# Tokens loaded first, the position DFT between modulation units, half of those units on VectorE, and a transposed copy of the tokens made by TensorE

## The edit

The tables and the tokens are loaded ahead of all units, and the transposed tokens are no longer loaded: TensorE transposes the 40 blocks of the tokens, four to a bank, and ScalarE copies each bank out. The eight early modulation units are now four "mod" units (the shift, on TensorE as before) and four "modv" units (the scale, as row sums on VectorE), one after the other in the stream. The position DFT is cut into three pieces which stand ahead of, and between, the first mod units. The function that computes row sums is shared with the later mod2 units.

```diff
--- before.py
+++ after.py
@@ -71,7 +71,8 @@
 
 
 MOD1 = 8
-STREAM = [("mod", i) for i in range(MOD1)]
+MODH = MOD1 // 2
+STREAM = [(name, i) for i in range(MODH) for name in ("modv", "mod")]
 STREAM += [("q", i) for i in range(4)] + [("wkT", i) for i in range(4)]
 
 
@@ -98,7 +99,7 @@
 SPLIT += [("ffn_in", i) for i in range(FFN_IN)] + [("ffn_out", i) for i in range(FFN_OUT)]
 STREAM += SPLIT
 UNIT = {name: n for n, name in enumerate(STREAM)}
-PE_UNITS = [name for name in STREAM if name[0] not in ("mod2", "wk_own") and name not in SPLIT]
+PE_UNITS = [name for name in STREAM if name[0] not in ("modv", "mod2", "wk_own") and name not in SPLIT]
 PE_UNITS += SPLIT[:WOUT] + [("wk_own", 0)] + SPLIT[WOUT:]
 USED = {name: n + 1 for n, name in enumerate(PE_UNITS)}
 COUNT = {}
...
@@ -217,6 +218,7 @@
         den = at("den", [P, DH * T], c_ut)
         rec = at("rec", [P, DH * T], c_ut)
         assert c_ut[0] <= ut_at + 4 * KD * H * T
+        modj_a = at("modj_a", [P, D], [og_at])
         qs = at("qs", [P, 2, KQ, H, TL], [xe_at])
         qs_lo = at("qs_lo", [P, 2, KQ, H, TL], [xe_at], F32R)
 
@@ -314,8 +316,9 @@
         g1_dram = nc.dram_tensor("g1_dram", [2, KD, P], F32, kind="Internal").ap()
         g2_dram = nc.dram_tensor("g2_dram", [2, KD, P], F32, kind="Internal").ap()
 
-        smalls_in, tables_in, xT_in, xo_in, crow_in = (
-            sem(n) for n in ("smalls_in", "tables_in", "xT_in", "xo_in", "crow_in"))
+        smalls_in, tables_in, xo_in, crow_in = (
+            sem(n) for n in ("smalls_in", "tables_in", "xo_in", "crow_in"))
+        xT_done, xT_ok, modv_used = sem("xT_done"), sem("xT_ok"), sem("modv_used")
         c_done = sem("c_done")
         pad_ok, crow_ok, mod2_used, scratch_ok = (sem(n) for n in ("pad_ok", "crow_ok", "mod2_used", "scratch_ok"))
         v_hi_ok, v_lo_ok, hc_hi_ok, hc_lo_ok = (sem(n) for n in ("v_hi_ok", "v_lo_ok", "hc_hi_ok", "hc_lo_ok"))
@@ -374,6 +377,8 @@
                         name, i = STREAM[u - RING]
                         if name == "mod2":
                             sp.wait_ge(mod2_used, i + 1)
+                        elif name == "modv":
+                            sp.wait_ge(modv_used, i + 1)
                         else:
                             sp.wait_ge(unit_done, USED[name, i])
                     name, i = STREAM[u]
@@ -382,17 +387,13 @@
             for g in range(2):
                 sp.dma_start(c2[32 * g:32 * g + 1, :], c_pair[g:g + 1, :]).then_inc(crow_in, 16)
             sp.dma_start(small_sb[:], smalls).then_inc(smalls_in, 16)
-            load_units(0, 6)
-            sp.dma_start(xo[:], x_own).then_inc(xo_in, 16)
-            load_units(6, 8)
             rows_end_at = table_at["e_c"][1]
             sp.dma_start(table_sb[:, 0:rows_end_at], tables[:, 0:rows_end_at]).then_inc(tables_in, 16)
             for s in range(ST):
                 sp.dma_start(xt[:, s, :], x_tok[s]).then_inc(xt_in[s], 16)
-            load_units(8, 11)
-            sp.dma_start(hl[:], xT[:, :, 0:NL]).then_inc(xT_in, 16)
-            sp.dma_start(hc_ctx[:], xT[:, :, NL:NT]).then_inc(xT_in, 16)
-            load_units(11, 16)
+            load_units(0, 5)
+            sp.dma_start(xo[:], x_own).then_inc(xo_in, 16)
+            load_units(5, 16)
             first_ffn = UNIT["ffn_in", 0]
             load_units(16, UNIT["o", 7])
             sp.dma_start(table_sb[:, rows_end_at:table_w], tables[:, rows_end_at:table_w]).then_inc(tables_in, 16)
@@ -489,29 +490,47 @@
             ins.then_inc(c_done, 1)
 
 
+            pe.wait_ge(tables_in, 16)
+            for n in range(2 * ST):
+                x_s, x_half = divmod(n, 2)
+                if x_half == 0:
+                    pe.wait_ge(xt_in[x_s], 16)
+                if n >= 3:
+                    pe.wait_ge(xT_ok, n - 2)
+                for j in range(4):
+                    k = 4 * x_half + j
+                    ins = nc.tensor.transpose(psum[:, 4 + n % 3, j * P:(j + 1) * P], xt[:, x_s, k * P:(k + 1) * P], ident)
+                ins.then_inc(xT_done, 1)
+
+            lat2 = lambda ap: ap.rearrange("p (f t) -> p f t", f=2)[:, :, 0:TL]
+            ctx2 = lambda ap: ap.rearrange("p (f t) -> p f t", f=2)[:, :, TL:T]
+
+            def positions(first, end):
+                for k in range(first, end):
+                    out = psum[:, BANK_POS[k // 3], (k % 3) * 2 * T:(k % 3 + 1) * 2 * T]
+                    group(lat2(out), [(xt[:, s, k * P:(k + 1) * P], e_l[:, s, :]) for s in range(LT)])
+                    ins = group(ctx2(out), [(xt[:, LT, k * P:(k + 1) * P], e_c)])
+                ins.then_inc(pos_done, 1)
+
+            def mod_shift(i):
+                two_tiles("mod", i, [psum[:, 7, 2 * n:2 * n + TP] for n in (2 * i, 2 * i + 1)], lambda k: csil[:, k, :])
+
+
+            pe.wait_ge(crow_ok, 1)
+            positions(0, 3)
             pe.wait_ge(csil_ok, 1)
             pe.wait_ge(pad_ok, 1)
-            for i in range(MOD1):
-                two_tiles("mod", i, [psum[:, 7, 2 * n:2 * n + TP] for n in (2 * i, 2 * i + 1)], lambda k: csil[:, k, :])
-
-
-            pe.wait_ge(tables_in, 16)
-            pe.wait_ge(crow_ok, 1)
-            lat2 = lambda ap: ap.rearrange("p (f t) -> p f t", f=2)[:, :, 0:TL]
-            ctx2 = lambda ap: ap.rearrange("p (f t) -> p f t", f=2)[:, :, TL:T]
-            for s in range(ST):
-                pe.wait_ge(xt_in[s], 16)
-            for k in range(KD):
-                out = psum[:, BANK_POS[k // 3], (k % 3) * 2 * T:(k % 3 + 1) * 2 * T]
-                group(lat2(out), [(xt[:, s, k * P:(k + 1) * P], e_l[:, s, :]) for s in range(LT)])
-                ins = group(ctx2(out), [(xt[:, LT, k * P:(k + 1) * P], e_c)])
-                if k in (2, 5, 7):
-                    ins.then_inc(pos_done, 1)
-            pe.wait_ge(ones_ok, 1)
+            mod_shift(0)
+            positions(3, 6)
+            mod_shift(1)
+            positions(6, 8)
             row = psum[:, 3, 0:2 * T]
             group(lat2(row), [(ones[:], e_l[:, s, :]) for s in range(LT)])
             group(ctx2(row), [(ones[:], e_c)]).then_inc(pos_done, 1)
-
+            mod_shift(2)
+            mod_shift(3)
+
+            pe.wait_ge(xT_ok, 2 * ST)
             pe.wait_ge(ho_ok, 2)
             for i in range(H):
                 two_tiles("q", i, half((4, 5), i), lambda k: wide(ho, k))
@@ -777,12 +796,19 @@
             act.wait_ge(c_done, 1)
             A(crow[:].rearrange("p g d -> p (g d)"), psum[:, 0:4, :].rearrange("p b n -> p (b n)"), ACT.Silu).then_inc(crow_ok, 1)
 
+            for n in range(2 * ST):
+                x_s, x_half = divmod(n, 2)
+                act.wait_ge(xT_done, n + 1)
+                k4 = slice(4 * x_half, 4 * x_half + 4)
+                out = hl[:, k4, x_s * P:(x_s + 1) * P] if x_s < LT else hc_ctx[:, k4, :]
+                A(out, blocks(4 + n % 3, 4, P), ACT.Copy).then_inc(xT_ok, 1)
+
             for b, (a, e) in enumerate(((0, 3), (3, 6), (6, 8))):
                 act.wait_ge(pos_done, b + 1)
                 A(xe[:, a:e, :, :].rearrange("p k f t -> p k (f t)"), blocks(BANK_POS[b], e - a, 2 * T), ACT.Copy).then_inc(xe_read, 1)
 
             act.wait_ge(mod_ok, 2)
-            act.wait_ge(xT_in, 32)
+            act.wait_ge(xT_ok, 2 * ST)
             for k in range(KD):
                 A(hc_ctx[:, k, :], hc_ctx[:, k, :], ACT.Identity, bias=mod[:, k, 1:2],
                   scale=mod[:, KD + k, 1:2]).then_inc(hc_ok, 1)
@@ -975,11 +1001,31 @@
 
             wide = lambda ap, g: ap.broadcast_to([P, KD, (TL, TC)[g]])
 
-            v.wait_ge(unit_done, USED["mod", 7])
-            V.tensor_tensor(mod[:, 0:2 * KD, :], psum[:, 7, 0:4 * KD].rearrange("p (n g) -> p n g", g=2),
-                            sml("bmod")[:, 0:2 * KD].unsqueeze(2).broadcast_to([P, 2 * KD, 2]), ALU.add).then_inc(mod_ok, 1)
-            v.wait_ge(mod_ok, 1)
-            V.tensor_scalar(mod[:, KD:2 * KD, :], mod[:, KD:2 * KD, :], 1.0, None, ALU.add).then_inc(mod_ok, 1)
+            def row_dots(name, i, at_n, before, scratch, used):
+
+                u = UNIT[name, i]
+                v.wait_ge(unit_in[u % RING], 16 * (u // RING + 1))
+                for r in range(2):
+                    w = ring[:, u % RING, r * D:(r + 1) * D]
+                    if before + r:
+                        v.wait_ge(scratch_ok, before + r)
+                    for g, out in enumerate((scratch, w)):
+                        ins = V.scalar_tensor_tensor(out=out, in0=w, scalar=1.0, in1=crow[:, g, :], op0=ALU.mult,
+                                                     op1=ALU.mult, accum_out=mod[:, at_n + r, g:g + 1])
+                        if g == 0:
+                            ins.then_inc(scratch_ok, 1)
+                ins.then_inc(used, 1)
+
+            v.wait_ge(crow_ok, 1)
+            for i in range(MODH):
+                row_dots("modv", i, KD + 2 * i, 2 * i, modj_a[:], modv_used)
+            bias = lambda a, e: sml("bmod")[:, a:e].unsqueeze(2).broadcast_to([P, e - a, 2])
```

(34 more changed lines are left out.)

## What the kernel has to compute

```python
mod = silu(c) @ w_mod + b_mod            # (6 * 1024) for each group
sh1, sc1, g1, sh2, sc2, g2 = split(mod, 6)
h = x * (1 + sc1) + sh1                  # every token of the group
q, k, v, o, gt, uf, ga, gb = split(h @ w_in)
# mLSTM in both directions from q, k, v and gates;
# fourier(uf): real part of the DFT over positions and group channels
merged = sigmoid(ga) * y_a + sigmoid(gb) * (fourier(uf) @ w_branch_b)
x = layer_norm(ALPHA * x + g1 * (merged @ w_out))
h2 = x * (1 + sc2) + sh2
x = layer_norm(ALPHA * x + g2 * ((silu(a) * u) @ w_ffn_out))   # a, u = split(h2 @ w_ffn_in)
```

## Baseline

| what | value |
|---|---|
| time, median of 3 | 441.02 us |
| profiled execution, span of the slowest core | 433.7 us (cores 426.4 to 433.7) |
| TensorE matmuls busy, weight loads busy | 405.6 us (94%), 334.3 us (77%) |
| VectorE, ScalarE, GpSimd busy | 285.8 us (66%), 153.1 us (35%), 30.0 us (7%) |
| the 15 transposes of 64 columns at L564, together; median of one | 1.07 us; 222 ns |
| DMA | 130.18 MB, 300 GB/s over the span |
| TensorE busy in 0-20, 20-40, 40-50, 50-60 us | 14.16, 20.00, 7.02, 10.00 us |
| TensorE busy in 60-75, 75-90, 90-110, 110-150 us | 15.00, 15.00, 20.00, 39.88 us |
| TensorE busy in 150-200, 200-250, 250-300, 300-433 us | 49.47, 50.00, 50.00, 115.09 us |
| share of busy DMA engines in the same twelve windows | 0.86, 0.99, 0.99, 1.05, 0.98, 1.01, 1.00, 1.01, 0.89, 0.83, 1.00, 0.86 |

### Its profile

How to read it: one execution, slowest core, us unless ns; L and a number is a source line. 1 busy time by engine, 2 the same in 40 slices (tenths; PEclk the granted TensorE clock), 3 DMA queues, 4 the chain that set the end, 5 groups by cost and what they waited for, 6 DMA issues and landing times.

```text
span 433.7 us, 6267 instructions; the slowest of 8 cores (426.4 to 433.7 us)
## 1 busy us (share of the span) xinstructions
PE 405.6 (94%) x2631; PEld 334.3 (77%) x2631; DVE 285.8 (66%) x398; ACT 153.1 (35%) x195; POOL 30.0 (7%) x47
## 2 busy tenths in 40 slices
PE   4997999999999999999999999999987987999992
PEld 2997996999989978999976679999654644565551
DVE  2001030399369979997976966516999777889785
ACT  3000130620010460034535630005656656676660
POOL 0000089100000000000000000000025000000000
PEclk9999899999999999999999999999999999999997
DMA  7999999999999999792799999999999999999910
GB/s 197 327 321 342 338 304 335 340 343 341 341 346 335 308 346 327 216 311 79 212 328 337 348 339 348 270 341 334 326 228 351 334 295 345 342 349 338 342 72 30
DMA packets 20740, 130.18 MB, mean 300 GB/s; under 512 B 2197, under 2 KB 3382, under 8 KB 5960
## 3 DMA queue, kind: packets, MB, share of 16 engines
q1 hardware_dynamic: 20712, 129.78, 91.4%
HBM read 128.90 MB, written 0.87 MB: 299 GB/s over the span
## 4 chain that ended last, share of the span: by engine, by line
PE 56%; DMA 25%; DVE 8%; SPq 5%; ACT 3%; issue 2%; DVEq 0%; ACTq 0%
PE psum L476 26%; PE psum L454 12%; DMA xt<-in_x_tok 5%; DMA ring<-in_w_ffn_in 5%; DMA ring<-in_w_ffn_out 5%; PE psum L641 5%; PE psum L643 5%; PE psum L642 5%; DMA g_dram<-g_sb 5%; DMA ring<-in_w_o 4%; SPq L391 2%; DVE ring_lo L1220 2%; PE psum L523 2%; SPq L380 1%; ACT w_hi L889 1%
## 5 line engine op out<-in xcount | busy, mean ns | idle before, releaser
L1220 DVE TENSOR_TENSOR ring_lo<-ring,w_hi 128x2048 fp32r<-128x2048 f32 (+1 forms) x40 | 88.2, 2217 | 27.0 <-ACT w_hi L889 26.4
L889 ACT ACTIVATE w_hi<-ring 128x2048 fp32r<-128x2048 f32 (+1 forms) x40 | 71.2, 1788 | 61.4 <-DMA ring<-in_w_ffn_in 23.9
L476 PE MATMUL psum<-ho,ring 128*128 128x112 f32 (+1 forms) x640 | 72.5, 275 | 0.1
L476 PEld LDWEIGHTS psum<-ho,ring 128*128 128x128 f32 x640 | 72.0, 192 | 0.4 <-DMA ring<-in_w_o 0.3
L1011 DVE SCALAR_TENSOR_TENSOR modj<-ring,crow 128x1024 f32<-128x1024 f32 x32 | 39.0, 1220 | 8.1 <-DMA ring<-in_w_mod 8.0
L1011 DVE SCALAR_TENSOR_TENSOR ring<-ring,crow 128x1024 f32<-128x1024 f32 x32 | 39.0, 1220 | 0.0
L641 PE MATMUL psum<-w_hi,h_hi 128*80 128x512 f32 x88 | 35.2, 400 | 2.3 <-DVE ring_lo L1220 2.3
L643 PE MATMUL psum<-w_hi,h_lo 128*80 128x512 f32 x88 | 34.7, 394 | 0.0
L642 PE MATMUL psum<-ring_lo,h_hi 128*80 128x512 f32 x88 | 34.6, 393 | 0.0
L476 PEld LDWEIGHTS psum<-csil,ring 128*128 128x128 f32 x256 | 30.2, 200 | 4.6 <-issue 4.6
L476 PE MATMUL psum<-csil,ring 128*128 128x112 f32 x256 | 30.4, 284 | 3.1 <-DMA ring<-in_w_mod 3.1
(11 more groups left out here) (229 smaller groups left out, 606.9 us busy)
## 6 DMA issues: line engine op xcount, KB each, us to landing
ring<-in_w_mod SPq DMA_DIRECT2D x24, 1024.0 KB, 17.0
ring<-in_w_ffn_in SPq DMA_DIRECT2D x22, 1024.0 KB, 23.3
ring<-in_w_ffn_out SPq DMA_DIRECT2D x11, 1024.0 KB, 22.5
ring<-in_w_o SPq DMA_DIRECT2D x8, 1024.0 KB, 20.7
ring<-in_w_wv SPq DMA_DIRECT2D x8, 1024.0 KB, 10.0
ring<-in_w_wa SPq DMA_DIRECT2D x8, 1024.0 KB, 12.5
ring<-in_w_q SPq DMA_DIRECT2D x4, 1024.0 KB, 23.8
ring<-in_w_wkT SPq DMA_DIRECT2D x4, 1024.0 KB, 16.6
```

The source lines that it names most:

```text
L476: ins = mm(out[:, 0:x.shape[1]], w, x, start=n == 0, stop=n == len(pairs) - 1)
L889: A(w_hi[n % NS][:, cols], ring[:, u % RING, cols], ACT.Copy).then_inc(hi_ok, 1)
L1220: V.tensor_tensor(ring_lo[:, slot, cols], ring[:, slot, cols], w_hi[n % NS][:, cols].bitcast(F32), ALU.subtract).then_inc(lo_ok, 1)
```

## Timing with the edit

Change in run time: -1.1%.

The kernel after takes 435.77 us (median of 4 runs, 434.5 to 437.09), the kernel before 440.55 us (median of 4, 439.86 to 441.24). The ratio is 0.9893, with a 95% interval of 0.986 to 0.9925: faster by 1.1%. In a second comparison the medians were 436.04 and 441.94 us, a quotient of 0.987; the ratio and interval on record for it are the same as for the first (0.9893, 0.986 to 0.9925).

What follows compares the result with a forecast made beforehand. The prediction took loads to bound the front until the queries are projected, and TensorE from there to the feed-forward part. 441.0 less 6.5 us for the earlier query start is 434.5, with half a microsecond for TensorE gaps 435.0 us (431.5 to 439.0).

Steps and rivals of the forecast that it cites:

- the dropped load only keeping later weights ahead of it: Load queue: dropping the transposed load takes off 2.6 MB, 8 us at 329 GB/s, so later units stay as far ahead.
- TensorE hardly waits between the queries and the feed-forward part: After the queries' projection: TensorE busy all of 50 to 110 us, nearly so to 300 us, so only the query start counts.
- The gain at the start of q: Query matmuls: last modulation unit lands about 42 us, plus 3.8 and 2.3 us; q starts at 48.1, not 54.65: 6.5 us gained.
- The 2.3 us from its end to q: Between the last modulation unit's matmuls and the query matmuls: bias and "ho" take 2.3 us.
- The clock: TensorE ahead of q: late start, waits, lower clock and VectorE's row sums put q at 57 us, kernel 443; slower 0.05.
- The transposes and the DFT under the loads: Front of the kernel: position DFT (12 us) and 40 transposes (some 6 us with evictions) run on TensorE while units arrive.
- VectorE keeps up: Early modulation: VectorE's row sums take 4.9 us a unit, keep pace with every second unit; last lands 3 us before TensorE's.
- The gain carries to the end: From q to the kernel's end: later units come at least as far ahead as q, so the 6.5 us gain survives.

## Afterwards

### Why the prediction was right about the time, and where its steps missed

(Two profiles were taken of each kernel; q is the projection of the own tokens to queries, the gate matmuls follow it, the units of o are weights of 1 MB used behind those, and the row transposes are 15 small transposes behind the units of o. Stage times are means of the 8 cores, from the second pair unless said otherwise, since the first profile of the kernel before caught an execution some 4 us faster than the rest.) The prediction was 435.0 us (431.5 to 439.0) by an earlier start of the query matmuls, with the dropped load only keeping later weights ahead of it. The time was right; the reason was less than half of the story, and that the two errors nearly cancelled was luck.

**The main cause is the 2.6 MB that are no longer loaded.** With the transposed load alone left out of the kernel before (ScalarE copied the untransposed tokens to its place, so the output was not the reference's), and nothing reordered, it took 436.99 us in place of 441.83 (ratio 0.9882), as much as the whole change brought (0.9893). With a dead load of the same size put back into the changed kernel the ratio was back at 0.9977. The place where this shows is some 60 us behind the load itself. In the kernel before, the last unit of o landed at 118.7 us, in the kernel after at 109.8, though its load was issued only 1.7 us earlier. With the bytes TensorE started that unit as it landed, on all 8 cores; without them it had been there for 4.6 us. TensorE waited 2.4 us for units of o in the kernel before. On the slowest core the wait was 2.89 us, and the unit behind it then ran at a lower clock, 6.85 us for 3.80. The stretch from the gate matmuls to the row transposes took 62.3 us with the load and 58.6 us without it. This could be seen in the first profile of the kernel before. On its slowest core the chain of work that ended last runs through the load of that unit, and TensorE starts on it within 0.05 us of its landing (start us, us, what):

```profile
97.99 19.20 DMA ring<-in_w_o
117.18 0.04 issue
117.23 3.80 PE psum L476 x32
```

In the changed kernel with the dead load, where q comes earlier, the last q unit had to wait as well: from the start of q to the gate matmuls it took 19.6 us in place of 15.5.

This fits what the Trainium skill says in "TensorE: Matmul & The Clock Gate", Part 1: the hardware gives the engine either half or all of its clock, by how busy it has lately been. The granted clock of 0.63 behind the wait and of 0.66 around the last modulation unit agree with it, and so do the fillers.

Step by step:

- **"TensorE hardly waits between the queries and the feed-forward part": wrong.** The busy share of near 100% hid it. The core that was read lost only 0.3 us there in that profile (its units of o took 29.09 us, 28.75 is what they take without a wait); the mean of the cores was 1.4 us, and 2.4 us in the second profile. The chain that ended last had the load of o of 19.20 us on it all the same, and it was not counted. On a queue that is busy all of the time, bytes ahead of a consumer that catches up with it are time on the path. Its term was zero in the sum and measured 3.7 us (62.3 - 58.6).
- **The gain at the start of q: over-sized.** 6.5 us were forecast; the means of the cores went from 53.4 to 50.7 us, 2.7 us (2.0 between the two first profiles). The miss of 3.9 us has three parts. First, 54.65 us was one core's start, the latest of the eight in that profile (50.9 to 54.65 us): 1.3 us over the second profile's mean (and 2.2 over its own). Second, the last modulation unit started at 43.1 us where 42 was put in: 1.1 us. Third, it took 5.4 us in the mean (6.94 on one core) and not 3.8: 1.6 us. The 2.3 us from its end to q were right (2.2).
- **The clock: named only as the way to a slower time, and it did happen.** TensorE stood idle for some 2.5 us ahead of the last unit and 2.2 us ahead of q, and q then took 15.9 us in the mean in place of 14.5. So only 0.8 us (first profiles) to 1.7 us (second) of the earlier start were left when q was done. Filler matmuls in the two gaps (two of 128x512 in each, that nothing reads) gave 2.9 us back at that point, and the kernel took 432.15 and 433.2 us.
- **The transposes and the DFT under the loads: right, at a somewhat different price.** On the slowest core the transposes took from 8.75 to 16.9 us, some 8 us in place of 6. They were paced by TensorE itself (one each 0.21 us for the first 24 and each 0.11 us for the last 16, though the granted clock reads 1.00 in both stretches) and by the tokens' landing (0.29 and 0.20 us), and not by ScalarE, whose copies of 0.60 us each waited for TensorE. They cost nothing: TensorE still waited 1.7 us for the first unit behind them, and 1.1 to 2.4 us on the other cores of both profiles.
- **VectorE keeps up: right, and it matters.** On the slowest core its last row sum ended at 43.3 us, TensorE's last unit at 49.3. With all eight units on TensorE the kernel took 443.01 us, ratio 1.0042.
- **The gain carries to the end: right, within 1.5 us.** From the row transposes to the end it is 304.2 us before and 303.8 after in the second profiles, 303.5 and 305.0 in the first.

With the second profiles the sum is: 2.65 us at the start of q, less 0.99 by the slower q, 3.73 by the waits for o and the clock behind them, and 0.46 behind that: 5.8 us of mean span. The forecast of 6 us came near since one term was too large by about as much as another was left out; nothing in the prediction made them meet.

The order's own share is not settled by the times of the slowest core. With the bytes in place it brought 0.2%, which the interval doesn't tell from nothing (0.9977, 0.9951 to 1.0002); with them gone, the change and the kernel that only lost the load are within each other's intervals. The means of all cores' spans, 435.1 us before, 430.7 with the load alone left out and 428.5 after, give the bytes 4.4 us and the order some 2 us, the latter from four executions against ten.

### What to carry to other kernels

Where one queue is busy all of the time, look for the places where a consumer catches up with it, however far behind the load in question and however short the wait: bytes ahead of such a place are time as soon as the slack there is used up (here leaving out 2.6 MB alone moved a landing from 118.7 to 110.3 us, of which 5.1 us became slack), and starting the consumer earlier uses up that slack. Count a wait of TensorE of 2 to 3 us with the slow matmuls that follow; when it can't be removed, matmuls that nothing reads may be cheaper than idling (two times show it here). Take a baseline from the mean of all cores, and compare one profile's spans with those of the other executions before reading a difference of 1% from it.

### What was not expected of the hardware

- Two matmuls of 128x512 in each of two gaps, 1.90 us a gap, that nothing reads, took 2.6 to 3.6 us off the kernel. The Trainium skill, "TensorE: Matmul & The Clock Gate", Part 1, puts the cost of the ramp below 1% of a usual span; here it was 0.6 to 0.8%, so the runs agree, and it was half to three quarters of the 4.8 us that the change brought.
- The same idle time doesn't always cost the same. Waits of 2.22 and 2.44 us for a unit of o were followed by a unit of 3.80 us on two cores of the kernel before, waits of 2.24 and 3.09 us by units of 5.42 and 6.70 us on two others of the same execution.
- One kernel's cores end far apart and not in a fixed order: 424.0 to 432.8 us in one execution of the kernel after. The mean over the cores of the kernel before was 431.2 us in one execution and 433.0 to 437.3 us in 40 others, so a single profile can hide an effect of 1%.
